# Forget-gate products in four column strips, and the next tile's statistics inside the projection wave

### What is the reference?

```python
h = rmsnorm(x, g_pre_mix[l]) * (1.0 + sc_a) + sh_a
proj = h @ w_in[l]
fq, fk, fv, fg, sq, sk, sv = jnp.split(proj, split_idx, axis=-1)
# group A: forgetting attention; fg has 8 columns, one for each head
log_f = jax.nn.log_sigmoid(fg.astype(jnp.float32) + b_forget[l].astype(jnp.float32))
fox = forgetting_attention(fq, fk, fv, log_f)       # 8 heads of 128, bias by the cumulated log_f
swa = sliding_window_sink_attention(sq, sk, sv, swa_sinks[l])
mix = jnp.concatenate([fox, swa], axis=-1) @ w_out[l]
x = x + gt_a * rmsnorm(mix, g_post_mix[l])
h = rmsnorm(x, g_pre_mlp[l]) * (1.0 + sc_m) + sh_m
y = jnp.square(jax.nn.relu(h @ w_up[l])) @ w_down[l]
x = x + gt_m * rmsnorm(y, g_post_mlp[l])
```

### What does the change do?

Three things. The forget-gate weights are padded from 8 to 32 columns for each chunk, and four chunks run as four column strips of one bank; an 8-column selecting product in float32 adds the strips later, in `fg_post`. The next tile's squares and sums are issued earlier in the wave, and its reciprocal root and first four chunks at chunk 13, inside the wave. The value products lag two chunks behind at the start of waves 1 to 3, and the copies behind a wave come in another order. In wave 3 the modulation products are taken at every second chunk instead of every third.

```diff
+    selg = np.zeros((128, 8), np.float32)
+    for c in range(4):
+        selg[32 * c:32 * c + 8] = np.eye(8, dtype=np.float32)
...
     def n_stat(t, q):
-        bk = banks[(2, 3, 7, 7)[t]]
+        bk = banks[(2, 6, 0, 6)[t]]
...
-    def fg_mm(t, k, bk):
-        pe([mm(bk(p=(0, 8)), wfg(slice(k * 8, k * 8 + 8)), hT(t, k), k == 0, k == KC - 1)], [wfg(), hT(t, k)], [bk()])
+    def fg_mm(t, g, bk):
+        pe([mm(bk(p=(32 * c, 32 * c + 32)), wfg(slice((4 * g + c) * 32, (4 * g + c) * 32 + 32)), hT(t, 4 * g + c), g == 0, g == 3)
+            for c in range(4)], [wfg(), hT(t, slice(4 * g, 4 * g + 4))], [bk()])
...
     def fg_post(t):
         sl = slice(t * TS, t * TS + TS)
-        act(lf(sl, p=(0, 8)), lf(sl, p=(0, 8)), AF.Exp, bias=bfg(slice(1, 2), p=(0, 8)), scale=-1.0)
+        bk = banks[5]
+        pe([mm(bk(p=(0, 8)), selg(), lf(sl), True, True)], [selg(), lf(sl)], [bk()])
+        act(lf(sl, p=(0, 8)), bk(p=(0, 8)), AF.Exp, bias=bfg(slice(1, 2), p=(0, 8)), scale=-1.0)
...
+    def wave(t, k, lag=0):
+        wave_qk(t, k)
+        if k >= lag:
+            for i in range(0 if k == lag else k, k + 1):
+                wave_v(t, i)
+        if k % 4 == 3:
+            fg_mm(t, k // 4, bank_set(t)[2])
+
     def wave_out(t):
         b = bank_set(t)
-        act(lf(slice(t * TS, t * TS + TS), p=(0, 8)), b[2](p=(0, 8)), AF.Copy)
...
+        act(lf(slice(t * TS, t * TS + TS)), b[2](), AF.Copy)
+        ev_k(0)(t)(b[1])
         ev_q(0)(t)(b[0])
-        ev_k(0)(t)(b[1])
...
+            RH.start(0, 2)
             R1.start(3)
-            RH.start(0, 2)
         for k in range(KC):
-            wave(t, k)
+            wave(t, k, 2)
             if t + 1 < NT:
-                if k in (6, 9, 12, 15):
-                    n_stat(t + 1, k // 3 - 2)
+                if k in (1, 4, 7, 10):
+                    n_sq(t + 1, k // 3)
                 if k in (3, 6, 9, 12):
-                    n_sq(t + 1, k // 3 - 1)
-            if t == 3 and k % 3 == 2:
+                    n_stat(t + 1, k // 3 - 1)
+                if k == 13:
+                    n_rstd(t + 1)
+                    for kk in range(4):
+                        n_z(t + 1, kk)
+            if t == 3 and k % 2 == 1:
                 F._side()
-        if t + 1 < NT:
-            n_rstd(t + 1)
-            for k in range(4):
-                n_z(t + 1, k)
...
-    din("wfg", [128, KC * 8])
+    din("wfg", [128, KC * 32])
```

More of the change, by code:

```diff
@@ L331, in _consts @@
         sel4[32 * c, c] = 1.0
+    selg = np.zeros((128, 8), np.float32)
+    for c in range(4):
+        selg[32 * c:32 * c + 8] = np.eye(8, dtype=np.float32)
     return {
-        "k_ident": ident.astype(bf), "k_maskc": maskc.astype(bf), "k_maskswa": maskswa.astype(bf),
+        "k_selg": selg, "k_ident": ident.astype(bf), "k_maskc": maskc.astype(bf), "k_maskswa": maskswa.astype(bf),
         "k_cos": np.concatenate([cos, cos], axis=0), "k_sin": np.concatenate([-sin, sin], axis=0),
@@ L366, in program @@
     Ctok, condpad, wfg = B["Ctok"], B["condpad"], B["wfg"]
+    selg = B["selg"]
     identF, sel4, sinks, esink = B["identF"], B["sel4"], B["sinks"], B["esink"]
@@ L462, in program @@
     dma("sp", sinks(), dram(T["sinksB"]), "s_sk")
+    dma("sp", selg(), dram(T["k_selg"]), "s_sg")
     P.op("dve", lambda e: e.memset(condpad().ap, 0.0), [], [condpad()])
@@ L745, in program @@
     F = Fill()
-    def fg_mm(t, k, bk):
-        pe([mm(bk(p=(0, 8)), wfg(slice(k * 8, k * 8 + 8)), hT(t, k), k == 0, k == KC - 1)], [wfg(), hT(t, k)], [bk()])
+    def fg_mm(t, g, bk):
+        pe([mm(bk(p=(32 * c, 32 * c + 32)), wfg(slice((4 * g + c) * 32, (4 * g + c) * 32 + 32)), hT(t, 4 * g + c), g == 0, g == 3)
+            for c in range(4)], [wfg(), hT(t, slice(4 * g, 4 * g + 4))], [bk()])
     def fg_bias():
         bk = banks[2]
-        pe([mm(bk(0, 1, p=(0, 8)), wfg(slice(k * 8, k * 8 + 8)), shb(slice(k, k + 1)), k == 0, k == KC - 1) for k in range(KC)],
+        pe([mm(bk(0, 1, p=(0, 8)), wfg(slice(k * 32, k * 32 + 8)), shb(slice(k, k + 1)), k == 0, k == KC - 1) for k in range(KC)],
            [wfg(), shb()], [bk()])
@@ L808, in bank_set, with wave_qk, wave_v @@
         return [banks[i] for i in ((0, 1, 2, 4, 5), (6, 3, 2, 4, 5))[t % 2]]
-    def wave(t, k):
+    def wave_qk(t, k):
         h = hT(t, k)
-        bs_ = bank_set(t)
-        for o, b in zip(bs_, (qh[0], R1.bufs[W["k"]])):
+        for o, b in zip(bank_set(t), (qh[0], R1.bufs[W["k"]])):
             pe([mm(o(), b(slice(k * 128, k * 128 + 128)), h, k == 0, k == KC - 1)], [b(), h], [o()])
-        fg_mm(t, k, bs_[2])
+    def wave_v(t, k):
+        h = hT(t, k)
         b = R1.bufs[W["v"][k // 8]]
@@ L818, in wave @@
         for i in range(2):
-            ob = bs_[3 + i]
+            ob = bank_set(t)[3 + i]
             pe([mm(ob(bi * 256, bi * 256 + 256), hT(t, k, slice((2 * i + bi) * 128, (2 * i + bi) * 128 + 128)),
                    b(slice(kk * 256, kk * 256 + 256)), k == 0 and bi == 0, k == KC - 1 and bi == 1) for bi in range(2)], [b(), h], [ob()])
+    def wave(t, k, lag=0):
[5 more added lines that the diff above has]
+            fg_mm(t, k // 4, bank_set(t)[2])
     def wave_out(t):
         b = bank_set(t)
-        act(lf(slice(t * TS, t * TS + TS), p=(0, 8)), b[2](p=(0, 8)), AF.Copy)
         for i in range(2):
@@ L1471, in build @@
     din("wA", [36, 128, 2048])
-    din("wfg", [128, KC * 8])
+    din("wfg", [128, KC * 32])
+    din("k_selg", [128, 8])
     din("b_fg", [8, 2])
@@ L1533, in build @@
     o = buf("rr", o, [TS], F32)
+    buf("wfg", o, [KC * 32], BF16)
     o = buf("qrot", o, [TS], F32)
@@ L1539, in build @@
     o = buf("condpad", o, [KC, 32], BF16)
-    o = buf("wfg", o, [KC * 8], BF16)
-    for nm, n, dt in (("identF", 8, F32), ("sel4", 4, F32), ("sinks", 8, F32), ("esink", 8, F32), ("bfg", 2, F32), ("cc", 16, F32),
+    for nm, n, dt in (("identF", 8, F32), ("selg", 8, F32), ("sel4", 4, F32), ("sinks", 8, F32), ("esink", 8, F32), ("bfg", 2, F32), ("cc", 16, F32),
                       ("shb", 16, BF16), ("bq", 8, F32), ("bqb", 2, BF16), ("bs", 10, F32), ("bsw", 10, F32)):
@@ L1610, in _host_inputs @@
         "wA": np.ascontiguousarray(np.stack(wA)),
-        "wfg": np.ascontiguousarray(w_in[:, C_FG:C_FG + 8].reshape(16, 128, 8).transpose(1, 0, 2).reshape(128, 128)),
+        "wfg": np.ascontiguousarray(np.pad(w_in[:, C_FG:C_FG + 8].reshape(16, 128, 8).transpose(1, 0, 2),
+                                           ((0, 0), (0, 0), (0, 24))).reshape(128, 512)),
         "b_fg": np.ascontiguousarray(np.stack([g["b_forget"][0]] * 2, axis=1)),
```

### What did one profiled run look like?

How to read it: one execution, slowest core, us unless ns; L and a number is a source line. 1 busy time by engine, 2 the same in 40 slices (tenths; PEclk the granted TensorE clock), 3 DMA queues, 4 the chain that set the end, 5 groups by cost and what they waited for, 6 DMA issues and landing times.

```text
span 3055.3 us, 39513 instructions; the slowest of 8 cores (3038.3 to 3055.3 us)
## 1 busy us (share of the span) xinstructions
PE 2903.6 (95%) x15284; PEld 1398.7 (46%) x15284; DVE 943.4 (31%) x1514; ACT 775.4 (25%) x1276; POOL 451.4 (15%) x601
## 2 busy tenths in 40 slices
PE   3899989999998899999999999999999999999997
PEld 1346434565444444444444444444444444444446
DVE  1324555345555466642111000000233201111105
ACT  1302344555545345432111000000111000111212
POOL 1010000000001255520000011111100000000222
PEclk9899999999999999999999999999999999999999
DMA  9865654534537223454444455555688654445854
GB/s 184 226 108 102 101 99 80 83 66 73 93 71 142 73 111 124 139 117 76 76 76 76 83 98 97 90 98 98 145 190 191 112 80 77 77 76 97 159 82 145
DMA packets 107464, 327.95 MB, mean 107 GB/s; under 512 B 11632, under 2 KB 28144, under 8 KB 100880
## 3 DMA queue, kind: packets, MB, share of 16 engines
q0 software_dynamic: 58896, 213.97, 43.4%
q1 hardware_dynamic: 48384, 111.46, 10.9%
HBM read 497.32 MB, written 42.01 MB: 177 GB/s over the span
## 4 chain that ended last, share of the span: by engine, by line
PE 85%; DVE 5%; DMA 4%; issue 3%; ACT 3%; POOL 1%; DVEq 0%; SPq 0%; ACTq 0%; POOLq 0%
PE bank L390 85%; DMA ring<-wA 1%; DVE bank L410 1%; DVE bank L415 1%; POOL acc L410 1%; DMA xstA<-xP 1%; ACT Pb L407 1%; DVE Y L410 1%; ACT rr L407 1%; DMA rsh<-wMB 0%; ACT acc L407 0%; DMA xstB<-xP 0%; DVE sq L415 0%; ACT qrot L407 0%; ACT sq L407 0%
## 5 line engine op out<-in xcount | busy, mean ns | idle before, releaser
L390 PE MATMUL bank<-mix,rung 128*128 128x512 bf16 x4096 | 885.0, 379 | 0.0
L390 PE MATMUL bank<-a,rung 128*128 128x512 bf16 (+1 forms) x4096 | 858.4, 372 | 0.6 <-DMA rung<-wD 0.6
L390 PEld LDWEIGHTS bank<-mix,rung 128*128 128x128 bf16 x4096 | 400.8, 98 | 484.3 <-issue 1.7
L390 PEld LDWEIGHTS bank<-a,rung 128*128 128x128 bf16 x4096 | 400.7, 98 | 457.4 <-issue 0.8
L390 PE MATMUL bank<-hT,ring 128*128 128x512 bf16 x1536 | 404.9, 389 | 5.7 <-DMA ring<-wA 2.8
L407 ACT ACTIVATE a<-bank 128x512 bf16<-128x512 f32 x256 | 152.7, 597 | 914.5 <-DVE bank L421 914.4
L421 DVE TENSOR_SCALAR bank<-bank 128x512 f32<-128x512 f32 x256 | 166.1, 695 | 646.4 <-PE bank L390 646.4
L407 ACT ACTIVATE Pb<-bank,Ctok 128x512 bf16<-128x512 f32 (+1 forms) x320 | 193.7, 623 | 293.3 <-DVE bank L410 290.8
L390 PE MATMUL bank<-mix,WO 128*128 128x512 bf16 x1024 | 235.6, 383 | 14.0 <-ACT sq L407 12.7
L410 POOL TENSOR_TENSOR acc<-acc,sq 128x512 f32<-128x512 f32 x172 | 215.8, 1267 | 193.8 <-ACT sq L407 188.5
L410 DVE TENSOR_TENSOR bank<-bank,cfb 128x512 f32<-128x512 f32 (+1 forms) x320 | 191.4, 615 | 140.6 <-PE bank L390 136.8
(11 more groups left out here) (142 smaller groups left out, 1746.7 us busy)
## 6 DMA issues: line engine op xcount, KB each, us to landing
rung<-wU POOLq DMA_DIRECT2D x128, 512.0 KB, 5.5
rung<-wD POOLq DMA_DIRECT2D x124, 512.0 KB, 5.6
ring<-wMB POOLq DMA_DIRECT2D x64, 512.0 KB, 5.8
ring<-wA POOLq DMA_DIRECT2D x38, 512.0 KB, 6.5
Y<-xP SPq DMA_DIRECT2D x16, 1024.0 KB, 5.0
x1s<-Y SPq DMA_DIRECT2D x16, 1024.0 KB, 3.9
rmod<-wMA POOLq DMA_DIRECT2D x16, 512.0 KB, 24.5
xstA<-xP SPq DMA_DIRECT2D x8, 1024.0 KB, 15.5
```

Of the source, the lines that this page charges most:

```text
L390: ins = e.matmul(o, lhsT=l, rhs=rh, start=st, stop=sp)
```

### How long did it take before?

| what | before |
|---|---|
| time, median of 3 runs | 3055.07 us (3054.26 to 3485.77) |
| profiled execution: its time, its span | 3056.83 us, 3055.3 us |
| spans of the 8 cores | 3038.3 to 3055.3 us |
| busy share of TensorE, VectorE, ScalarE, GpSimd | 95%, 31%, 25%, 15% |
| chain that ended last: TensorE, VectorE, DMA | 85%, 5%, 4% |
| starts of waves 1, 2 and 3 | 104.1, 133.5 and 163.4 us |
| wait of TensorE for the first normalised chunk, at each of the three | 2.4, 2.4, 2.4 us |
| wait for the value bank right behind it | 0.5, 0.5, 1.1 us |
| chain ahead of wave 1: transfer of the second tile of x | 83.3 to 97.7 us |
| DMA share, 62 to 86.7, 86.7 to 104, 104 to 133.4, 133.4 to 163 us | 0.94, 0.99, 1.01, 0.34 |

### What was expected?

TensorE was taken to bound the kernel in the projection waves, with waits at wave boundaries. Savings of 15 + 10 + 1.5 - 3.5 = 23 us, with later work moving up, gave 3032 us, range 3024 to 3042 us.

### Did it help?

The edit saved 0.61% of the run time.

| what | before | after |
|---|---|---|
| time, median | 3054.87 us | 3036.22 us (18.65 us less) |
| ratio, 95% interval | | 0.9939 [0.9923, 0.9955] |
| profiled execution: span of the slowest core | 3055.3 us | 3034.3 us |
| spans of the 8 cores | 3038.3 to 3055.3 us | 3022.1 to 3034.3 us |

A forecast was written before the change was run, and what follows sets the result against it.

The forecast's parts named there:

- The strips: Waves 1 to 3: four forget-gate products run as one group of column strips, saving 5.0 us a wave, 15 us.
- the selecting products: Cost set against the savings: four float32 products, two instructions each, estimated at 0.9 us a product, 3.5 us.
- The net term: Forget gate in waves 1 to 3: 15 us saved by strips, against 3.5 us for the four selecting products.
- The boundaries: Between tiles 1, 2 and 3: earlier statistics and lagging value products remove nearly all of 5.5 us each, 10 us.
- The start: Wave 0 and the boundary behind it stay under the input's transfers, so only 1.5 us is counted there.
- The step that failed: Behind the waves: the TensorE work that follows moves up with the 23 us saved, giving 3032 us.
- the way to the other side: Strips run one behind the other and eight modulation steps wait for weights, ending near 3060 us; no separate chance given.
- the sum of 23 us: Whole change: 15 for strips, 10 for boundaries, 1.5 for wave 0, less 3.5 for selecting products.

### Why was the prediction right, and where its terms were off?

The main cause of the gain is that TensorE no longer stands still and slows down between the projection waves. With the next tile's statistics, reciprocal root and first chunks inside the wave and the value products two chunks behind, with the banks and the order of copies that belong to this, and nothing else of the change, the stretch from the start of wave 1 to the end of the forget-gate part fell by 15.1 us and the kernel by 14.4 us. The four-strip forget gate alone gave 8.3 us in the stretch and 6.9 us of time. Both together gave 22.5 us in it, and the third part, modulation products at every second chunk of wave 3 instead of every third, took 6.1 us back, the mean of two comparisons (5.8 and 6.3 us).

*The strips.* The prediction put a forget-gate product at 0.41 us and a group of four strips at 0.40 us, 5.0 us saved in each of three waves. Those prices hold: a chunk went from 1.29 to 0.87 us without its forget-gate product, and a group of four costs 0.42 us. The Trainium skill, "TensorEngine Tiling (Array Packing)", section "Theoretical Speedup", gives up to 4x for a small dimension of at most 32. The trace agrees, 0.42 us for the four against 4 x 0.42 us. Against the saving stand the selecting products, put at 3.5 us together; they move the next start by 0.95 us each, 3.8 us. The net term was 11.5 us, and the part alone gave 8.3 us. What it met were other waits. The value products had stood behind the forget-gate product, which hid part of their own wait (2.8 us before, 4.8 us with the strips alone), and the modulation weights were waited for 1.1 us longer.

*The boundaries.* The prediction took 5.5 us from the window of wave 2 and its boundary, counted it for two boundaries and kept 10 us; this term was mis-sized, it measured 15.1 us. In the kernel before, the two waits for the next tile's first normalised chunk that the change closed are 4.7 us, and the waits for the value banks, which the copies behind a wave set free, are 2.8 us at all three boundaries. The granted clock went from 0.89 to 1.00 over 30 us and from 0.87 to 1.00 over 26 us, about 3.3 and 3.4 us of lost rate. Together these are about 14 us, of which under 1 us is counted twice, since the low clock covers part of the waits for the value banks. The value-bank wait of wave 1 and the longer one of wave 3 (1.1 us against 0.5 us) had been left out, and the window ended 0.4 us before the wait ahead of wave 3 did (163.0 and 163.4 us). What is left to 15.1 us, 1 to 2 us, stays open.

*The clock.* Behind the wait ahead of wave 2 of the kernel before, 512 columns took 0.43 us (distance of two starts) at a granted clock of 0.50 (134 to 140 us, core 5), later 0.22 us at 1.00: 1.2 and 2.4 GHz, the two levels. The Trainium skill, "TensorE: Matmul & The Clock Gate", Part 1, says that an idle TensorE falls to half rate and comes back after sustained work. The trace agrees: the half clock stands behind a wait of 2.4 us, and with the boundaries closed the window of wave 2 stands at 1.00.

*The start.* Wave 0 and the wait behind it were to give 1.5 us. Wave 1 began 0.9 us earlier, but its start moves by 2 us between runs of the same kernel (102.1 and 104.5 us), so this term can't be told from nothing.

*The step that failed* is that all work behind the waves would move up with them. The prediction named the wait for modulation weights as the way to the other side, joined to strips that don't overlap, and put no price for it into the sum. The strips did overlap, and the wait came all the same: 5.9 to 7.5 us on each core against 0.5 us at most before, with slower products behind it. Eight modulation products in a shorter wave ask for a load every 2.2 to 2.4 us, with four buffers, while one lands every 3.0 us by estimate, at a DMA share of 1.03. With five products in the wave, as before, a load is asked for every 3.0 to 3.5 us, the wait was at most 1.9 us, and the time on one chip was 5.5 us lower.

So the sum of 23 us was near what the two parts give, 22.5 us in the stretch and 21.3 us of time, because two errors cancelled: the strips were put 3.2 us too high and the boundaries 5.1 us too low. The faster cadence then took about 6 us away. The change gave 18.65 us by the medians of the result, and 15.9 us when it was timed again. That 3036.22 us lies in the range of 3024 to 3042 us is in part luck: the main mechanisms were right, their sizes and the work behind them were not.

### What carries over to other kernels?

When a stage is made shorter, list every transfer that it used to cover and compare loads for each microsecond: here the faster cadence asked the same ring for more just as the stage lost about a third of its length. Price a boundary by all that follows it, the clock's slow start and the next bank's copy too, not by its wait alone, and look at every boundary. An expensive small product can be the cover of a wait next to it, so its removal is worth its price only if that wait is moved as well.

### What did the runs show of the hardware?

A product with 8 stationary columns costs more than its 512 moving columns: 0.42 us of a 1.29 us chunk, where a 128-column product of the same length costs 0.22 us. The four strips of 32 columns cost no more as a group than that single product, 0.42 us. Of these, 0.31 us are the distance from the forget-gate product's start to the next at full clock (0.33 us for the strips), and another 0.09 us is a later start of its own; the runs don't show why. A float32 product of 512 columns with 8 stationary ones moved the next start by 0.95 us, as two instructions (217.95 to 218.90 us in the kernel after, core 5). A wait of TensorE of 2.4 us between two waves was followed by 6.6 to 7 us at half the granted clock, about 3.3 us of lost rate: the slow start cost more than the wait.
